# Broadcast ahead of the scores in an mLSTM scan, and another order of the experts' groups

**Trace summary.** The page is one execution under the profiler, slowest core; times in us unless marked ns, Lnnn a source line. Parts: engine busy times, 40 slices in busy tenths (PEclk is TensorE's granted clock), DMA queues, the critical chain, the costliest instruction groups (busy, mean ns, idle before and its releaser), DMA issues. The chain is left out here.

```text
span 2698.8 us, 33037 instructions
## 1 busy us (share of the span) xinstructions
PE 2248.0 (83%) x12252; PEld 1368.6 (51%) x12252; DVE 1005.1 (37%) x2084; ACT 635.1 (24%) x1310; POOL 161.5 (6%) x157
## 2 busy tenths in 40 slices
PE   4999886779998799988898519987689799888885
PEld 3887544568876444333333118865467543333332
DVE  3312555763343532111111285135665523222223
ACT  2322334232223111111111014224254311111111
POOL 0000000000000111111111230000000010000000
PEclk7999887889999899999999859988789899999997
DMA  6113453226723279999999562220034679999995
GB/s 244 63 48 125 157 219 144 76 93 235 271 102 137 101 285 405 420 420 415 417 412 410 230 259 94 79 78 1 1 115 177 246 286 404 419 420 419 419 419 214
DMA packets 95777, 639.74 MB, mean 237 GB/s; under 512 B 15168, under 2 KB 15168, under 8 KB 38656
## 3 DMA queue, kind: packets, MB, share of 16 engines
q1 hardware_dynamic: 74160, 578.85, 53.4%
q0 software_dynamic: 21456, 58.75, 5.8%
HBM read 606.57 MB, written 50.36 MB: 243 GB/s over the span
## 5 line engine op out<-in xcount | busy, mean ns | idle before, releaser
L2152 PE MATMUL banks<-weights,gatheredT 128*32 128x512 f32 (+2 forms) x1544 | 295.1, 596 | 33.7 <-DMA weights<-in_wexp 32.2
L2461 PE MATMUL banks<-weights,gatheredT 128*32 128x512 f32 (+1 forms) x1136 | 202.9, 656 | 47.4 <-DMA weights<-in_wexp 42.1
L352 PE MATMUL banks<-weights_r,hT_high 128*128 128x512 f32 (+1 forms) x592 | 229.4, 387 | 0.0
L2152 PEld LDWEIGHTS banks<-weights,gatheredT 128*32 128x32 f32 (+2 forms) x1544 | 102.3, 126 | 215.2 <-issue 211.7
L2177 PE MATMUL banks<-weights,actT 128*32 128x512 f32 (+2 forms) x688 | 150.4, 598 | 8.9 <-DMA more_weights<-in_wexp 4.7
L2461 PEld LDWEIGHTS banks<-weights,gatheredT 128*32 128x32 f32 (+1 forms) x1136 | 59.1, 126 | 170.4 <-issue 170.4
L350 PE MATMUL banks<-hT_high,weights_high_in 128*128 128x512 f32 (+1 forms) x336 | 127.3, 379 | 14.9 <-DVE weights_r L379 14.9
L2268 DVE COPY actT<-banks 128x256 f32<-128x256 f32 x44 | 18.7, 424 | 317.5 <-PE banks L2162 317.5
L379 DVE TENSOR_TENSOR weights_r<-weights,weights_high_in 128x512 fp32r<-128x512 f32 (+1 forms) x128 | 79.6, 658 | 135.4 <-ACT weights_high_in L372 135.4
L352 PEld LDWEIGHTS banks<-weights_r,hT_high 128*128 128x128 f32 x592 | 113.6, 192 | 21.8
L352 PE MATMUL banks<-hT_high,weights_r 128*128 128x512 f32 (+1 forms) x336 | 122.9, 366 | 0.0
(11 more groups left out here) (486 smaller groups left out, 4135.0 us busy)
## 6 DMA issues: line engine op xcount, KB each, us to landing
weights<-in_wexp SPq DMA_DIRECT2D x308, 1024.0 KB, 26.9
weights<-in_wseq SPq DMA_DIRECT2D x44, 2048.0 KB
more_weights<-in_wexp SPq DMA_DIRECT2D x52, 1024.0 KB, 27.3
weights<-in_wseq SPq DMA_DIRECT2D x14, 3072.0 KB
y_rows<-constants SPq DMA_DIRECT2D x4, 5632.0 KB, 25.4
x_resident<-in_wexp SPq DMA_DIRECT2D x12, 1024.0 KB
constants<-in_wexp SPq DMA_DIRECT2D x12, 1024.0 KB, 27.9
h_rows<-weights SPq DMA_DIRECT2D x6, 512.0 KB, 8.5
```

The costliest lines, as they stand in the source:

```text
L352: return T.matmul(out, *second, start=False, stop=False), T.matmul(out, *third, start=False, stop=stop)
L2152: last = T.matmul(PS[at:at + many, 2 + p, :], b.xT[:, p, 4 * c + k, at:at + many], weights(rank, c, k), start=c == k == 0, stop=c == 1 and ...
L2461: last = T.matmul(PS[at:at + many, 2 + p, :], b.xT[:, p, 4 * c + k, at:at + many], weights(rank, c, k), start=c == k == 0, stop=c == 1 and ...
```

**Starting point.**

| what | value |
|---|---|
| median of 3 runs | 2697.12 us (2695.0 to 2699.43) |
| the profiled execution | 2700.61 us, span 2698.8 us |
| PE busy | 2248.0 us (83%) |
| VectorE busy | 1005.1 us (37%) |
| ScalarE busy | 635.1 us (24%) |
| DMA moved | 639.74 MB, mean 237 GB/s |
| weights of experts in pieces of 1 MB | 27 us from issue to landing |

**Computes.**

```python
def step(carry, inp):                      # mlstm_scan, chunks of 128 tokens, both directions, 4 heads
    c_st, n_st, m_st = carry
    qc, kc, vc, ic, fc = inp
    bcum = jnp.cumsum(fc, axis=-1)
    dmat = jnp.where(tril, bcum[..., :, None] - bcum[..., None, :] + ic[..., None, :], -jnp.inf)
    inter = bcum + m_st[..., None]
    m_t = jnp.maximum(inter, jnp.max(dmat, axis=-1))
    s = jnp.einsum('bhtd,bhsd->bhts', qc, kc) * jnp.exp(dmat - m_t[..., None])
    a_inter = jnp.exp(inter - m_t)
    num = jnp.einsum('bhts,bhse->bhte', s, vc) + a_inter[..., None] * jnp.einsum('bhtd,bhde->bhte', qc, c_st)
    den = jnp.sum(s, axis=-1) + a_inter * jnp.einsum('bhtd,bhd->bht', qc, n_st)
    h_out = num / jnp.maximum(jnp.abs(den), jnp.exp(-m_t))[..., None]
    ...
    c_new = decay[..., None, None] * c_st + jnp.einsum('bhtd,bhte->bhde', wk, vc)

def run_block(args):                       # grouped_experts, one block of tokens of one expert
    xb, e = args
    return swiglu(xb, w_eg[e], w_eu[e], w_ed[e])
```

**Change tried.** On PE, the broadcast of a step is issued before the step's scores and before the filler products, no longer behind both. The order of the experts' groups is made from (2x+1)/times, no longer from x/times, so that each occurrence stands in the middle of its share of the list, and all groups no longer begin with an occurrence at zero.

```diff
@@ class Plan
         fixed, groups = CLASSES[l]
-        turns = sorted((x / times, g) for g, (group, times) in enumerate(groups) for x in range(times))
+        turns = sorted(((2 * x + 1) / times, g) for g, (group, times) in enumerate(groups) for x in range(times))
         order = [q for x, g in turns for q in groups[g][0]]
@@ mlstm_stage, tensor
                 b0, b1, b2, b3 = banks(u)
                 if u >= 2:
                     pe.wait_ge(s_st, u - 1)
+                pe.wait_ge(s_r, u + 1)
+                T.matmul(PS[:, b0, :], e.ones, DG[:, u % 2].rearrange("p h s -> p (h s)"), start=True, stop=True
+                         ).then_inc(s_rbc, 1)
                 if u in outs:
                     for h in range(4):
                         last = T.matmul(PS[:, b1, h * P:h * P + P], m.cqT[:, h, t * P:t * P + P],
@@
                 if 2 <= u <= fills:
                     e.fill.products(pe, banks(u - 1)[3], 4, KT)
-                pe.wait_ge(s_r, u + 1)
-                T.matmul(PS[:, banks(u)[0], :], e.ones, DG[:, u % 2].rearrange("p h s -> p (h s)"), start=True, stop=True
-                         ).then_inc(s_rbc, 1)
                 if u >= 1:
                     rest(u - 1)
```

**After the run.** About level: a run takes 0.38% less time than it did.

The kernel after takes 2687.55 us (median of 20 runs), the kernel before 2699.1 us (20 runs beside them). The ratio is 0.9962, 95% interval 0.9952 to 0.9972, which on the 2697.12 us of the first table is 10.2 us less. The profiled executions span 2698.8 and 2689.2 us, 9.6 us apart, so the two traces can be set against each other stage by stage.

A forecast was written before the change was run, and what follows sets the result against it. The prediction took VectorE's broadcast waits to matter in the scan and weight transfers to bound layer 0's experts. The scan's 4 us and the experts' 5 us sum to 9 us less, 2688 us, range 2678 to 2697.

The forecast's parts named there:

- the two terms that were foreseen: The scan, 4 us less, and the experts of layer 0, for which 5 us were counted.
- The first step of layer 0: Layer 0's scan: VectorE's 4.64 us broadcast wait falls to about 1.5 us; next step's PE work pushed back, 2.3 us counted.
- The filler steps: Three layer 0 scan steps with filler products: bias addition waits longer, some 0.7 us lost each, 2 us together.
- The late steps: Layer 1's scan: only about 0.5 us won of roughly 1.2 per step; six or seven steps give 3 to 4 us.
- The experts of layer 0: Weight transfers stall about 9 us between 1000 and 1015 us; (3,3,2) in front shortens this, 5 us counted.
- one expert: Layer 0's experts: (3,3,2) in front frees one expert a block earlier, worth up to 7.5 us of transfer.
- The other side: Stall moves to blocks 8 and 9 and grows, filler steps lose 1 us each: about 2703 us; chance of slower 0.10.
- The experts of layer 1: Layer 1's experts: the two group orders give the transfers the same work within 1 us.

**Why the prediction was right in the sum, and where its steps missed.**

**The main cause.** The broadcast matmul moved ahead of the scores accounts for about 7.3 of the 10.2 us: with it alone the ratio was 0.9973 (0.9959 to 0.9988). The order of the experts' groups gives 2.3 us, read from the experts' stage of layer 0 (596.0 us before, 593.7 with the order alone, 593.8 with both). The forecast was 9 us less, 4 from the scan and 5 from the experts; the kernel takes 10.2 us less by the ratio. The scans gave the 4 us (0.9 in layer 0, 3.2 in layer 1), the experts 2.2 instead of 5, and the stages behind the scans, of which nothing was said, 3.6 us (2.5 and 1.1). So the sum came out by luck: the two terms that were foreseen gave 6.3 us.

**The first step of layer 0: right in size.** It was said that VectorE's 4.64 us wait for the first broadcast falls to about 1.5 us, that the next step gives some of it back, and that 2.3 us stay. The wait fell to 2.17 us, as the broadcast took 2.08 us where it had taken 1.13 behind the filler products, and nothing was given back in the next step: counted from the start of the scan, the first reduction and the next broadcast both stand 2.5 us earlier. The two misses cancel.

**The filler steps: the right sign, too small.** It was said that the three steps with filler products lose 2 us together, as the bias addition waits longer for them. With the broadcast put back behind them in these steps alone, layer 0's scan was 3.3 us shorter. What was counted is there only in part: from the state update to the next reduction each of the three steps grew from 4.43 to 4.87 us, 1.3 us together and not 2. The other 2 us are waits for PE's later products. Set against the run with the broadcast behind the filler products, the second and the third step were granted a clock of 0.87 and 0.87, not 0.97 and 1.00; the numerators' product took 1.79 us in the third, not 1.16, and VectorE waited 1.88 us for it, not 1.25; in the second it waited 0.79 us for the change of the state, where it had not waited. So the step that was mis-sized is this loss, 3.3 us against 2, and what it lacked is the granted clock.

**The late steps: right in the mechanism.** It was said that VectorE would overtake ScalarE and win only about 0.5 us in such a step. In that step the state update moved from 9.78 to 10.22 us earlier, 0.44 us, with a new wait of 1.10 us for ScalarE. But the total is not made of equal halves of a microsecond. The two steps ahead of it won 1.5 and 2.0 us, and the last one gave 1.7 us back, in which the numerators' product took 1.93 us and not 1.12. Another 0.9 us was won in an early step that has neither scores nor filler products, so that its order on PE is the same in both kernels; there the broadcast took 1.13 us and not 2.08 (first before, then after):

```profile
1910.18 2.08 PE L1170 MATMUL banks<-diag,constants 128*128 128x512 f32 x2 [1.22 <-DVE c_state L1268]
```

```profile
1904.87 1.13 PE L1120 MATMUL banks<-diag,constants 128*128 128x512 f32 x2 [1.22 <-DVE c_state L1268]
```

Together that is the 3.2 us by which layer 1's scan is shorter in the kernel after; five executions with the same change there gave 3.2 to 5.4 us, with the granted clock of the stage between 0.73 and 0.79.

**What was not foreseen: stages that the change does not touch.** Behind layer 0's scan, four stretches with the same instructions (out-gate, output products, norm, route) are together 2.5 us shorter. One behind layer 1's is 1.1 us shorter (201.3 to 200.2 us), but there a kernel with the old scan also took 200.3 us, so that part may be scatter. The largest difference is in the norm before the experts, with its trace before (first) and after:

```profile
849.60:876.40 26.80, 19.13 (x69) 9.72 (x68) 5.94 (x22) 7.59 (x17) 0.00 (x0) 0.81 0.56 216
```

```profile
847.40:872.00 24.60, 16.98 (x68) 9.26 (x67) 5.91 (x21) 7.57 (x16) 0.00 (x0) 0.86 0.51 196
```

The same matmuls took 19.13 and 16.98 us of PE, at a mean granted clock of 0.81 and 0.86, while VectorE and ScalarE took the same. The next stretch gave 1.2 us of this back (64.0 to 65.2 us, 0.90 to 0.87). With the change in layer 1 alone, layer 0's stretches kept their old times. From the out-gate to the route, merge included, the four kernels without layer 0's changed scan took 389.2 to 389.6 us and the four with it 386.7 to 387.8, so the changed scan brings at least 1.4 us of this. The norm alone does not show it: two of the four with it took 26.3 and 26.4 us at 0.81, nearly as before, and one of these has the same instructions up to there as the kernel after. That the changed scan does this through the times at which TensorE falls to 1.2 GHz and rises to 2.4 again is what these rows suggest; why it falls at another place so far behind the scan was not tested. The Trainium skill, TensorE: Matmul & The Clock Gate, under "What's actually happening", has a gate with these two rates, set by how busy the engine has been, and says that the number of slow matmuls at a start differs between runs of one kernel. The traces agree: the same code of layer 1's scan was granted 0.73 to 0.79 in five kernels.

**The experts of layer 0: the stall was found, its gain was too large.** It was said that with (3,3,2) in front an expert's weights are freed a block earlier, worth up to 7.5 us of transfer, and 5 us were counted. Measured: 2.3 us of the stage, and idle time of the transfers down from 10.8 to 8.7 us. The step that failed is "one expert": rooms are refilled strictly in the order in which pieces were asked for, and there the second piece belongs to the block's other expert, which is needed into the next block. So one piece of 1 MB gets past, and not three; at 420 GB/s that is 2.5 us. With the pieces of that block asked for expert by expert, a second one got past: 8.7 to 6.4 us of idle time, and 1.1 us more off the stage.

**The other side.** It was feared that the stall moves to the place of the first (5,1,2) and grows. With three such groups in front, two of them behind the usual stall, the transfers ran at full share (1.01) past the further ones and the stage took 595.7 us: no further stall, so nothing to move. The kernel after itself shows the same: from 100 to 540 us behind the first gather its transfers lack 3.0 us of full share, and 3.2 us before. The experts of layer 1 were counted as the same within 1 us: 515.9 us in both.

**What to carry to other kernels.**

Putting the instruction that the next engine waits for in front is worth doing where nothing else on the way of that engine waits for what is pushed back; here that holds for the scores but not for the filler products: with the broadcast left behind the products layer 0's scan took 98.4 us, and 101.7 with it ahead of them. Taking a wait off one engine is not yet time won: of 16.5 us taken off VectorE's wait for the broadcast, 12.8 came back as waits for other work. In a ring of buffers that is refilled in order, what an early release is worth is counted to the next buffer that is not free, and not by all that the release frees. Where stages end for all engines together, compare two traces stretch by stretch: the same code in an untouched stage took 24.6 or 26.8 us here, and one execution's span is no measure of a change of 0.4%.

**What the runs showed of the hardware.**

Stages got shorter here by a change of a stage ahead of them, with their instructions the same: the out-gate behind layer 0's scan took 31.7 us at a granted clock of 0.92 in three kernels with the changed scan and 32.1 us at 0.87 in the fourth, and 32.4 or 32.5 us at 0.87 or 0.88 in the four without it. They also differ between executions: the norm took 24.6 us at 0.86 in two kernels with the changed scan, 26.3 and 26.4 us at 0.81 in the two others with it, and 26.7 to 26.9 us at 0.81 in all four without it. In the kernel before, while TensorE was busy throughout (5.00 of 5.00 us, clock 1.00), the DMA queues stood nearly idle at 13 GB/s, and from some 10 us later, with PE as busy (30.00 of 30.00 us), ran at 414 GB/s: the transfers' bound of a stage can have holes that a table of engine shares over the whole span doesn't show.
